# Final norm inside the last MLP, output projection by token tile, gated units in chunk order

## The chip, the cores and the metric

One Trainium2 chip, all eight of its NeuronCores. Each core runs the same program on one of the eight batch rows. The metric is the device time of the slowest core in microseconds. A core has the engines TensorE (PE in the rows; PEld is its weight load), VectorE (DVE), ScalarE (ACT), GpSimd (POOL) and SyncE (SP); POOL and SP mostly start transfers.

## What is computed

Two layers, each a token-mixing sub-layer and an MLP, then a norm. Cut to what matters:

```python
def rmsnorm(x, g):
    r = lax.rsqrt(jnp.mean(x * x, axis=-1, keepdims=True) + EPS)
    return (x * r) * g

for l in range(2):                       # x: (8, 2048, 1024) f32
    h = rmsnorm(x, norm1_g[l]) * (1.0 + sc1) + sh1
    ...                                  # four mixers A, B, C, D -> ys
    # B ends in gated units: y = gelu(...); y * sigmoid(y @ glu_w + glu_b)
    proj = jnp.einsum('blkw,kwd->blkd', ys, w_branch[l])
    gates = jax.nn.sigmoid(h @ w_gate[l] + b_gate[l])
    merged = jnp.einsum('blkd,blkd->bld', gates, proj)
    x = x + g1 * (merged @ w_out[l])
    h2 = rmsnorm(x, norm2_g[l]) * (1.0 + sc2) + sh2
    x = x + g2 * (jnp.square(jax.nn.relu(h2 @ w_ff1[l])) @ w_ff2[l])
return rmsnorm(x, final_g)
```

## The kernel before

A core holds x as `B.xT`: 8 chunks of 128 channels on the partitions, 2048 tokens along the row, in f32. Every engine has a program of its own (`pe_program`, `act_program`, `dve_program`, `pool_program`, `sp_program`), written out by hand; the order in it is the order of execution, and engines meet through counting semaphores (`flag`, `P.wait_ge`). A `join` lets every engine wait until all others have come to the same place.

The merge (`pe_merge`, `act_tile`, `dve_merge`) runs over 128 tiles t: t // 4 = w is a pair of branch and output chunk, t % 4 = tt the token tile of 512. A tile has 8 gate matmuls (L835), 4 projection matmuls (L851), a sigmoid on ACT (L1206) and one or two products on DVE (L1704, L1708). Branches come in the order 0, 3, 1, 2; branch 1 is the SSM mixer, tiles 64 to 95. Its input `B.yk` is loaded from the DRAM buffer `y_d` by `sp_y` (L2148), one load per token tile, each behind the projection four tiles earlier. Side pieces (`pe_side`) lie between the tiles: the gated units in tiles 6 to 12 (L814 on PE, L1237 on ACT, `dve_glu` L1679), the LRU's matmuls (L823) behind its convolution (L1775 on DVE, L1268 on ACT), in layer 0 also modulation rows (L805). The SSM's output lies in chunk order, 8 blocks i of 256 positions k, where a token is 8k + i. `dve_glu` writes its product in token order, so two bf16 values that it writes one after the other lie 8 elements, 16 bytes, apart:

```python
P.e.scalar_tensor_tensor(out=B.ybst[ob % 2].rearrange("p (k i) -> p i k", i=8)[:, 2 * ti:2 * ti + 2, :], ...)
```

The output projection follows: output chunk `do` outside, token tile inside (L884, 32 outputs of 8 matmuls); two weight buffers `B.wob`, two buffers `B.xin` for the old x, reloaded by SP from DRAM, 1 MB each, and the residual on DVE (L1843). Then a join.

The MLP norms its input for token tiles 0 and 1: ACT squares 128x4096 (L960), PE sums over channels with a matrix of ones (`pe_rms`, L541), ACT takes logarithm and exponential (L967, L969), DVE multiplies by chunk (L1386), ACT adds the shift (L975). Then four parts p, two token tiles at a time: 32 outputs of `w_ff1` (L917) with a square on ACT (L1339) and a mask on DVE (L1895), and 16 outputs of `w_ff2` (L930) with the residual on DVE (L1909); within a part the output chunk is outside and the token tile inside. The norms of tiles 2 and 3 lie inside part 1. Layer 0's MLP also carries preparation for layer 1.

After the second MLP and its join comes the final norm, one token tile after the other: square (L1361), sum (L943), root (L1365, L1367), eight products with `final_g` (L1923), 32 transposes of 128x128 f32 (L953) back to token rows, copies out of PSUM by ACT and DVE (L1373, L1930), and four output transfers (L2298) from two buffers.

Two strided reads serve the prediction as rows: L1477 on DVE reads `B.pr[:, :, 1]` and L1065 on ACT reads `ta[:, :, 8]`, both 64 f32 elements 36 bytes apart; L1463 and L1056 have the same shape without a step. L2159 loads 256-byte pieces, 128 to a transfer in the row shown.

## Time and profile before

| | us |
|---|---|
| timed runs | 2934.88, 3141.96, 3181.74 (median 3141.96) |
| profiled execution | 2939.01 |
| its span, slowest core (core 4) | 2937.1 |
| spans of the eight cores | 2906.3 to 2937.1 |
| mean granted TensorE clock | 0.926 to 0.931 of full speed |

The rows further down are of core 4 in the profiled execution. Times in them are microseconds from the start of the span, with ns where marked. A count such as x32 joins instructions of one line that follow each other. The bracket at the end of a row is how long the engine had been idle, and who released it. The clock column is the share of full speed that PE was granted: 1.00 is 2.4 GHz, 0.50 is 1.2 GHz, and values between are means over both.

### The profile page before, as it was taken

How to read it: one execution, taken by the hardware profiler on the slowest of the kernel's cores; microseconds unless marked ns; L12 is line 12 of the kernel's file. 1: busy time of each engine (PE TensorE's matmuls, PEld its weight loads, DVE VectorE, ACT ScalarE, POOL GpSimd, SP SyncE). 2: the span in 40 equal slices, each digit the busy share in tenths (PEclk: the TensorE clock that was granted, in tenths of full speed). 3: DMA queues.
4: the chain of work that ended last, by engine and by line, in shares of the span. 5: the costliest groups of instructions: out<-in, count | busy, mean ns of one | idle time of the engine just before them, and what ended most of it. 6: DMA issues, size and time to landing. Idle time of an engine off the chain costs nothing.

```text
span 2937.1 us, 36195 instructions; the slowest of 8 cores (2906.3 to 2937.1 us)
## 1 busy us (share of the span) xinstructions
PE 2510.1 (85%) x11853; PEld 1140.6 (39%) x11853; DVE 1591.3 (54%) x2064; ACT 1211.3 (41%) x1674; POOL 337.7 (11%) x551
## 2 busy tenths in 40 slices
...
GB/s 256 178 140 136 151 165 60 125 115 138 119 172 162 138 62 102 103 100 70 134 98 177 165 132 103 58 68 35 61 41 83 120 57 87 58 72 70 81 44 107
DMA packets 173478, 318.84 MB, mean 109 GB/s; under 512 B 43816, under 2 KB 95856, under 8 KB 167152
## 3 DMA queue, kind: packets, MB, share of 16 engines
...
q8 instruction: 101, 1.65, 0.2%
q14 instruction: 81, 0.66, 0.1%
...
## 4 chain that ended last, share of the span: by engine, by line
PE 67%; DVE 11%; ACT 8%; DMA 7%; issue 6%; SPq 0%; DVEq 0%; POOL 0%; ACTq 0%; POOLq 0%
PE ps L917 15%; PE ps L930 14%; PE ps L835 12%; PE ps L851 5%; PE ps L819 4%; PE ps L884 3%; DMA arena<-x 2%; PE ps L805 2%; PE ps L680 2%; DVE arena L1386 2%; PE ps L684 2%; ACT arena L975 1%; DVE arena L1679 1%; DMA arena<-adaw 1%; PE ps L594 1%
## 5 line engine op out<-in xcount | busy, mean ns | idle before, releaser
L835 PE MATMUL ps<-arena 128*128 128x512 bf16 x2048 | 494.9, 385 | 4.4 <-DMA arena<-wbr 4.4
L917 PE MATMUL ps<-arena 128*128 128x512 bf16 x2048 | 457.9, 385 | 26.9 <-ACT arena L975 16.9
L930 PE MATMUL ps<-arena 128*128 128x512 bf16 x2048 | 450.7, 381 | 14.4 <-DVE arena L1909 14.4
L1339 ACT ACTIVATE arena<-ps 128x512 f32<-128x512 f32 x256 | 152.7, 598 | 421.5 <-PE ps L917 381.9
L1206 ACT ACTIVATE arena<-ps,arena 128x512 f32<-128x512 f32 x256 | 175.0, 688 | 340.2 <-PE ps L835 338.1
L917 PEld LDWEIGHTS ps<-arena 128*128 128x128 bf16 x2048 | 200.9, 98 | 278.8 <-issue 46.4
L835 PEld LDWEIGHTS ps<-arena 128*128 128x128 bf16 x2048 | 198.7, 98 | 268.8 <-issue 42.0
L930 PEld LDWEIGHTS ps<-arena 128*128 128x128 bf16 x2048 | 199.6, 98 | 260.8 <-issue 23.6
L1895 DVE SCALAR_TENSOR_TENSOR arena<-ps,arena 128x512 bf16<-128x512 f32 x256 | 176.7, 691 | 208.7 <-ACT arena L1339 201.1
L851 PE MATMUL ps<-arena 128*128 128x512 bf16 x1024 | 265.1, 381 | 0.0
L1708 DVE SCALAR_TENSOR_TENSOR arena<-arena,ps 128x512 f32<-128x512 f32 x192 | 131.6, 685 | 243.8 <-PE ps L851 206.4
L1909 DVE SCALAR_TENSOR_TENSOR arena<-ps,arena 128x512 f32<-128x512 f32 x128 | 96.0, 752 | 270.0 <-PE ps L930 269.8
L851 PEld LDWEIGHTS ps<-arena 128*128 128x128 bf16 x1024 | 99.0, 98 | 132.2 <-issue 16.3
L1386 DVE SCALAR_TENSOR_TENSOR arena<-arena 128x512 f32<-128x512 f32 x128 | 90.7, 750 | 103.5 <-ACT arena L969 55.3
L819 PE MATMUL ps<-arena 128*128 128x512 bf16 x512 | 120.9, 378 | 2.1 <-DVE arena L1732 1.2
L884 PE MATMUL ps<-arena 128*128 128x512 bf16 x512 | 111.5, 378 | 3.4 <-DMA arena<-wout 2.3
L1953 POOL DMA_DIRECT2D arena<-adaw x160 | 85.9, 552 | 218.1 <-PE ps L805 182.3
L1942 POOL DMA_DIRECT2D arena<-wgate x64 | 34.7, 543 | 660.0 <-PE ps L851 660.0
L1704 DVE SCALAR_TENSOR_TENSOR arena<-arena,ps 128x512 f32<-128x512 f32 x64 | 44.4, 694 | 116.8 <-PE ps L851 95.6
L960 ACT ACTIVATE arena<-arena 128x4096 bf16<-128x4096 f32 x16 | 57.9, 3618 | 119.2 <-SPq L495 61.3
L1253 ACT ACTIVATE arena<-ps,arena 128x512 f32<-128x512 f32 x128 | 86.3, 686 | 49.8 <-DVE arena L1804 37.6
L594 PE MATMUL ps<-arena 128*128 128x512 bf16 x256 | 70.0, 439 | 36.4 <-ACT arena L982 25.6
...
## 6 DMA issues: line engine op xcount, KB each, us to landing
arena<-adaw POOLq DMA_DIRECT2D x160, 256.0 KB, 4.3
...
arena<-wff POOLq DMA_DIRECT2D x64, 512.0 KB, 7.3
...
arena<-angscr SPq DMA_DIRECT2D x128, 128.0 KB, 5.2
...
```

What stands on the lines that cost most here:

```text
L594: mm = P.e.matmul(banks[2 + i % 3], lhsT=B.wss[l][:, kc, j * 128:(j + 1) * 128], rhs=B.hT[:, kc, tt * 512:(tt + 1) * 512], start=kc == 0, ...
L819: mm = pe.matmul(bank, lhsT=B.wlr[part][:, kc, :], rhs=B.hT[:, kc, tt * 512:(tt + 1) * 512], start=kc == 0, stop=kc == 7)
L835: mm = pe.matmul(gate_bank(t), lhsT=B.wgb[w % 2][:, kc, :], rhs=B.hT[:, kc, tt * 512:(tt + 1) * 512], start=kc == 0, stop=kc == 7)
L851: mm = pe.matmul(proj_bank(t), lhsT=B.wbb[w % 2][:, kc, :], rhs=rhs[:, tt * 512:(tt + 1) * 512], start=kc == 0, stop=kc == 3)
L884: mm = pe.matmul(banks[(4, 5, 2, 0)[i % 4]], lhsT=B.wob[do % 2][:, kc, :], rhs=B.mrg[kc][:, tt * 512:(tt + 1) * 512], start=kc == 0, stop= ...
L917: mm = pe.matmul(banks[2 + g % 3], lhsT=B.w1b[fi % 2][:, kc, fc % 4 * 128:(fc % 4 + 1) * 128], rhs=B.h2[:, kc, t2 * 512:(t2 + 1) * 512], s ...
L930: mm = pe.matmul(banks[5 + o % 2], lhsT=B.w2b[di % 3][:, fc, :], rhs=B.f1[:, fc, t2 * 512:(t2 + 1) * 512], start=fc == 0, stop=fc == 15)
L1206: P.e.activation(out=B.sgt[t % 3], in_=gate_bank(t), func=AF.Tanh, bias=B.pcol[l][:, R_BG + k * 8 + dch:R_BG + k * 8 + dch + 1], scale=0.5 ...
L1339: act.activation(out=B.fsq[g % 2], in_=banks[2 + g % 3], func=AF.Square).then_inc(f_act.sem, f_act.mark(l, g))
L1386: dve.scalar_tensor_tensor(out=R.tmp[c % 2], in0=B.xT[:, c, sl], scalar=B.modA[l][:, a:a + 1], in1=R.rt[tt % len(R.rt)], op0=ALU.mult, op1 ...
L1708: dve.scalar_tensor_tensor(out=B.mtmp[b], in0=B.sgt[t % 3], scalar=1.0, in1=proj_bank(t), op0=ALU.add, op1=ALU.mult).then_inc(m_prod.sem, ...
L1895: dve.scalar_tensor_tensor(out=B.f1[:, fc, t2 * 512:(t2 + 1) * 512], in0=banks[2 + g % 3], scalar=0.0, in1=B.fsq[g % 2], op0=ALU.is_gt, op ...
```

## The change

Four edits.

Final norm: `final_g` comes as a matrix `fg` of 128 x 1024 instead of a column. x is transposed as it is (`pe_last_tr`), and one DVE operation (`dve_last`) takes the transposed block from PSUM, multiplies by the token's root and by `final_g`, and writes to one of four output buffers. The sum over channels has the squares as stationary operand and one column of ones as moving operand (`pe_last_sum`), so the root is a column per token. The norm of token tiles 0 and 1 lies in part 2 of the last MLP, that of tile 2 in part 3; only tile 3's lies behind. In part 3 the token tile is now outside, so its eight `w_ff2` blocks are all held at once (`B.w2z`).

Projection: the token tile is outside, all eight `w_out` blocks are held, `xin` holds 4 chunks of one token tile, and the MLP's norm of tiles 0 and 1 (`B.m_rms`) lies between the projection's outputs. The joins between merge and MLP, and those after the last MLP, are gone; the first MLP weights load after the last gate matmul.

Gated units: `dve_glu` writes in chunk order, contiguous, `y_d[1]` holds that order, `sp_y` fetches from each of the 8 blocks the 64 positions (128 bytes) of a token tile, and the projection matmul of branch 1 reads its 512 columns in the order k, i: neighbours in time lie 64 elements, 128 bytes, apart.

```diff
+    B.xin = [a.rearrange("p (c t) -> p c t", c=4) for a in (words(ut_top + 1024, L), B.a2)]
+    B.wob = [words(at, 512).bitcast(BF16).rearrange("p (k n) -> p k n", k=8) for at in (ut_top + 3072, ut_top + 3584, ut_top + 4100, ut_top + 4612, fixed + 7680, fixed + 8192, fixed + 5632, fixed + 7168)]
+    B.m_rms = Bufs()
+    A.top = gv_top
+    rms_bufs(B.m_rms, 1)
...
+    A.top = fixed + 2048
+    B.fgb = A.f32(D)
     B.osq = A.bf16(8 * 512).rearrange("p (c t) -> p c t", c=8)
...
-    B.yn = A.f32(8 * 512).rearrange("p (c t) -> p c t", c=8)
-    B.otok = [A.f32(D), A.f32(D)]
+    B.otok = [A.f32(D) for _ in range(4)]
+    B.ort = A.f32(16)
...
+        def pe_last_sum(P, tt):
+            P.wait_ge(o_act, "sq", tt, 3)
+            if tt == 0:
...
+            for n4 in range(4):
+                n = tt * 4 + n4
+                for c in range(8):
+                    mm = P.e.matmul(banks[0][:, n:n + 1], lhsT=B.osq[:, c, n4 * 128:(n4 + 1) * 128], rhs=B.onesb[:, 0:1], start=c == 0, stop=c == 7)
+            mm.then_inc(o_pe.sem, o_pe.mark("sum", tt))
+
+        def pe_last_tr(P, i):
+
+            n, cg = (i // 2, i % 2) if i < 24 else (12 + i % 4, i // 28)
+            if last_before(i) is not None:
+                P.wait_ge(o_tok, last_before(i))
+            for c4 in range(4):
+                c = cg * 4 + c4
+                P.wait_ge(f_dve, DEPTH - 1, "x", x_final(n // 4, c))
+                tr = P.e.transpose(out=last_bank(i)[:, c4 * 128:(c4 + 1) * 128], in_=B.xT[:, c, n * 128:(n + 1) * 128], identity=B.ident)
+            tr.then_inc(o_pe.sem, o_pe.mark("tr", i))
+
...
+            for c in (2 * k, 2 * k + 1):
+                P.wait_ge(f_dve, DEPTH - 1, "x", x_final(tt, c))
+            P.e.activation(out=B.osq[:, 2 * k:2 * k + 2, :], in_=B.xT[:, 2 * k:2 * k + 2, tt * 512:(tt + 1) * 512], func=AF.Square).then_inc(o_act.sem, o_act.mark("sq", tt, k))
...
+        def dve_last(P, i):
+
...
+            P.wait_ge(o_act, "rt", n // 4)
+            P.wait_ge(o_pe, "tr", i)
+            if n >= 4:
+                P.wait_ge(o_out[n % 4], n - 4)
+            sl = slice(cg * 512, (cg + 1) * 512)
+            P.e.scalar_tensor_tensor(out=B.otok[n % 4][:, sl], in0=last_bank(i), scalar=B.ort[:, n:n + 1], in1=B.fgb[:, sl], op0=ALU.mult, op1=ALU.mult).then_inc(o_tok.sem, o_tok.mark(i))
...
-                rhs = B.ycst if w >= 24 and kc == 3 else B.yk[:, kc, :]
-                mm = pe.matmul(proj_bank(t), lhsT=B.wbb[w % 2][:, kc, :], rhs=rhs[:, tt * 512:(tt + 1) * 512], start=kc == 0, stop=kc == 3)
+                rhs = (B.ycst if w >= 24 and kc == 3 else B.yk[:, kc, :])[:, tt * 512:(tt + 1) * 512]
+                if BRANCHES[w // 8] == 1:
+                    rhs = rhs.rearrange("p (i k) -> p k i", i=8)
+                mm = pe.matmul(proj_bank(t), lhsT=B.wbb[w % 2][:, kc, :], rhs=rhs, start=kc == 0, stop=kc == 3)
             mm.then_inc(m_mm.sem, m_mm.mark(l, "proj", t))
...
-            for do in range(8):
-                P.wait_ge(wo_in[do % 2], l, do)
-                for tt in range(4):
-                    i = do * 4 + tt
+            for tt in range(4):
+                for do in range(8):
+                    i = tt * 8 + do
+                    P.wait_ge(wo_in[do // 6], l, 5 if do < 6 else 7)
...
-                        mm = pe.matmul(banks[(4, 5, 2, 0)[i % 4]], lhsT=B.wob[do % 2][:, kc, :], rhs=B.mrg[kc][:, tt * 512:(tt + 1) * 512], start=kc == 0, stop=kc == 7)
+                        mm = pe.matmul(out_bank(i), lhsT=B.wob[do][:, kc, :], rhs=B.mrg[kc][:, tt * 512:(tt + 1) * 512], start=kc == 0, stop=kc == 7)
                     mm.then_inc(m_mm.sem, m_mm.mark(l, "out", i))
+                    if tt in (1, 2) and do == 3:
+                        P.wait_ge(m_sig, l, 126)
+                        pe_rms(P, l, 1, tt - 1, B.m_rms)
...
-                join(P, "pe", ("merge", l))
-                pe_rms(P, l, 1, 0, B.f_rms)
-                pe_rms(P, l, 1, 1, B.f_rms)
...
-            for tt in range(4):
-                P.wait_ge(o_act, "sq", tt)
-                for c in range(8):
-                    mm = pe.matmul(banks[0], lhsT=B.onesb, rhs=B.osq[:, c, :], start=c == 0, stop=c == 7)
-                mm.then_inc(o_pe.sem, o_pe.mark("sum", tt))
-                P.wait_ge(o_dve, "yn", tt)
-                for n4 in range(4):
...
-                        for c4 in range(4):
-                            tr = pe.transpose(out=bank[:, c4 * 128:(c4 + 1) * 128], in_=B.yn[:, cg * 4 + c4, n4 * 128:(n4 + 1) * 128], identity=B.ident)
-                        tr.then_inc(o_pe.sem, o_pe.mark("tr", n, cg))
+                            if l + 1 == DEPTH and g in (72, 82):
+                                pe_last_sum(P, (g - 72) // 10)
...
+                        if l + 1 == DEPTH:
+                            if o == 56:
+                                pe_last_sum(P, 2)
+                            for piece in last_pieces(o):
+                                pe_last_tr(P, piece)
+                if l + 1 < DEPTH:
...
+            pe_last_tr(P, 28)
+            P.wait_ge(f_dve, DEPTH - 1, "x", 62)
+            pe_last_tr(P, 29)
+            pe_last_sum(P, 3)
+            P.wait_ge(f_dve, DEPTH - 1, "x", 63)
+            pe_last_tr(P, 30)
+            pe_last_tr(P, 31)
...
+                P.wait_ge(m_x, l, 7)
+                P.wait_ge(mod_add, l, "h")
+                act_rms_sq(P, l, 1, 0, B.m_rms)
+                act_rms_rt(P, l, 1, 0, B.m_rms)
+                act_rms_h(P, l, 1, 0, B.m_rms, B.h2, half, range(3))
+                P.wait_ge(m_x, l, 15)
+                act_rms_sq(P, l, 1, 1, B.m_rms)
+                act_rms_h(P, l, 1, 0, B.m_rms, B.h2, half, range(3, 8))
+                act_rms_rt(P, l, 1, 1, B.m_rms)
+                act_rms_h(P, l, 1, 1, B.m_rms, B.h2, half)
...
-            P.e.scalar_tensor_tensor(out=B.ybst[ob % 2].rearrange("p (k i) -> p i k", i=8)[:, 2 * ti:2 * ti + 2, :], in0=B.sg[i % 2].rearrange("p (i k) -> p i k", i=2), scalar=1.0, in1=B.ygT[:, ob, 2 * ti:2 * ti + 2, :], op0=ALU.add, op1=ALU.mult).then_inc(
+            P.e.scalar_tensor_tensor(out=B.ybst[ob % 2].rearrange("p (i k) -> p i k", i=8)[:, 2 * ti:2 * ti + 2, :], in0=B.sg[i % 2].rearrange("p (i k) -> p i k", i=2), scalar=1.0, in1=B.ygT[:, ob, 2 * ti:2 * ti + 2, :], op0=ALU.add, op1=ALU.mult).then_inc(
...
+            for tt in range(4):
+                for do in range(8):
+                    i = tt * 8 + do
...
+                    P.wait_ge(x_re[i // 4 % 2], l, i // 4)
                     P.wait_ge(m_mm, l, "out", i)
-                    dve.scalar_tensor_tensor(out=B.xT[:, do, sl], in0=banks[(4, 5, 2, 0)[i % 4]], scalar=B.modh[l][:, do:do + 1], in1=B.xin[do % 2][:, sl], op0=ALU.mult, op1=ALU.add).then_inc(m_x.sem, m_x.mark(l, i))
+                    dve.scalar_tensor_tensor(out=B.xT[:, do, sl], in0=out_bank(i), scalar=B.modh[l][:, do:do + 1], in1=B.xin[i // 4 % 2][:, do % 4, :], op0=ALU.mult, op1=ALU.add).then_inc(m_x.sem, m_x.mark(l, i))
+                    if 13 <= i < 21 or 21 <= i < 29:
+                        dve_rms_part(P, l, 1, (i - 13) // 8, B.m_rms, (i - 13) % 8)
...
-                for c in range(8):
-                    fg = B.pcol[DEPTH - 1][:, R_FG + c:R_FG + c + 1]
-                    yn = dve.scalar_tensor_tensor(out=B.yn[:, c, :], in0=B.xT[:, c, full(tt)], scalar=fg, in1=B.ort, op0=ALU.mult, op1=ALU.mult)
...
                             P.wait_ge(f_mm, l, "f1", (fi - 2) * 8 + 7)
+                        else:
+                            P.wait_ge(m_mm, l, "gate", 127)
                         pool.dma_start(out=B.w1b[fi % 2], in_=W["wff1"][p % 2 * 4 + f].rearrange("p (k n) -> p k n", k=8)).then_inc(w1_in[fi % 2].sem, w1_in[fi % 2].mark(l, fi))
...
+                if BRANCHES[nb] == 1:
+                    for c in range(4):
+                        P.e.dma_start(out=B.yk[:, c, tt * 512:(tt + 1) * 512].rearrange("p (i k) -> p i k", i=8), in_=y_d[1, :, c].rearrange("p (i k) -> p i k", i=8)[:, :, tt * 64:(tt + 1) * 64]).then_inc(y_in[tt].sem, y_in[tt].mark(l, nb, c) if c < 3 else y_in[tt].mark(l, nb))
+                    continue
...
+                    if k >= 2:
+                        P.wait_ge(m_x, l, (k - 2) * 4 + 3)
+                    sp.dma_start(out=B.xin[k % 2], in_=xs_d.rearrange("c p t -> p c t")[:, k % 2 * 4:k % 2 * 4 + 4, k // 2 * 512:(k // 2 + 1) * 512]).then_inc(x_re[k % 2].sem, x_re[k % 2].mark(l, k))
...
-            P.wait_ge(o_out[0], 14)
-            P.wait_ge(o_out[1], 15)
+                P.wait_ge(o_tok, 2 * n + 1 if n < 12 else 16 + n)
+                sp.dma_start(out=out_d[n * 128:(n + 1) * 128, :], in_=B.otok[n % 4]).then_inc(o_out[n % 4].sem, o_out[n % 4].mark(n))
```

PE's row at the end of the merge and the start of the MLP, layer 1, as the program has it before. L851 is the projection of a tile, L884 the output projection, L541 the norm's sum, L917 and L930 the two MLP products:

```order
L851 MATMUL ps<-arena 128x512 x4
L884 MATMUL ps<-arena 128x512 x256
L541 MATMUL ps<-arena 128x512 x16
L917 MATMUL ps<-arena 128x512 x256
L930 MATMUL ps<-arena 128x512 x256
```

The same place after the change (L938, L971, L623, L1008 and L1026 are the same five):

```order
L938 MATMUL ps<-arena 128x512 x4
L971 MATMUL ps<-arena 128x512 x96
L623 MATMUL ps<-arena 128x512 x8
L971 MATMUL ps<-arena 128x512 x64
L623 MATMUL ps<-arena 128x512 x8
L971 MATMUL ps<-arena 128x512 x96
L1008 MATMUL ps<-arena 128x512 x256
```

The two sums moved from behind the 256 projection matmuls to behind the 96th and the 160th.

DVE at the same place before: L1843 is the projection's residual, L1386 the norm's product, L1895 and L1909 those of the MLP:

```order
L1719 TENSOR_TENSOR arena<-arena 128x512
L1843 SCALAR_TENSOR_TENSOR arena<-ps,arena 128x512 x32
L1386 SCALAR_TENSOR_TENSOR arena<-arena 128x512 x16
L1895 SCALAR_TENSOR_TENSOR arena<-ps,arena 128x512 x32
L1909 SCALAR_TENSOR_TENSOR arena<-ps,arena 128x512 x16
```

DVE after the change, from the last merge product on (L1939 residual, L1482 norm product):

```order
L1815 TENSOR_TENSOR arena<-arena 128x512
L1939 SCALAR_TENSOR_TENSOR arena<-ps,arena 128x512 x14
L1482 SCALAR_TENSOR_TENSOR arena<-arena 128x512
L1939 SCALAR_TENSOR_TENSOR arena<-ps,arena 128x512
L1482 SCALAR_TENSOR_TENSOR arena<-arena 128x512
```

The 16 norm products alternate with residuals from the 14th residual on; three residuals stand behind the last of them.

PE at the end of the program before, from the last part of the MLP on (L943 is the final norm's sum, L953 its transposes):

```order
L917 MATMUL ps<-arena 128x512 x256
L930 MATMUL ps<-arena 128x512 x256
L943 MATMUL ps<-arena 128x512 x8
L953 MATMUL ps<-arena 128x128 x32
L943 MATMUL ps<-arena 128x512 x8
```

The same after the change (L578 is the final norm's sum, L589 its transposes), up to where the pairs of 16 and 8 repeat:

```order
L1008 MATMUL ps<-arena 128x512 x256
L1026 MATMUL ps<-arena 128x512 x144
L578 MATMUL ps<-arena 128x1 x32
L1026 MATMUL ps<-arena 128x512 x16
L589 MATMUL ps<-arena 128x128 x8
L1026 MATMUL ps<-arena 128x512 x16
L589 MATMUL ps<-arena 128x128 x8
```

Eight transposes each now stand behind the last seven outputs, and behind them only one sum of 32 one-column matmuls and eight more transposes. In part 2 the 16 outputs are each followed by four transposes, and two sums stand between its first products.

## Rows read from the trace of the kernel before

**Rows 1.** The page of the slowest core, parts 1 and 4.
```profile
PE 2510.1 (85%) x11853; PEld 1140.6 (39%) x11853; DVE 1591.3 (54%) x2064; ACT 1211.3 (41%) x1674; POOL 337.7 (11%) x551
...
PE 67%; DVE 11%; ACT 8%; DMA 7%; issue 6%; SPq 0%; DVEq 0%; POOL 0%; ACTq 0%; POOLq 0%
```

**Rows 2.** Busy time by stretch: PE, PEld, DVE, ACT, POOL, clock, DMA, GB/s.
```profile
2787.00:2842.70 55.70, 55.67 (x258) 24.84 (x256) 12.20 (x17) 0.60 (x1) 2.65 (x5) 1.00 0.29 48
2842.70:2937.10 94.40, 36.88 (x160) 26.08 (x160) 33.40 (x49) 29.01 (x28) 0.00 (x0) 0.64 0.22 89
2858.30:2862.00 3.70, 3.66 (x18) 3.69 (x19) 0.69 (x1) 1.20 (x2) 0.00 (x0) 0.50 0.00 1
```

**Rows 3.** Timeline of the tail: start, us, engine, line, operation, [idle before <-releaser].
```profile
2837.76 4.91 PE L930 MATMUL ps<-arena 128*128 128x512 bf16 x22
...
2843.85 3.62 ACT L1361 ACTIVATE arena<-arena 128x4096 bf16<-128x4096 f32 x1 [55.68 <-DVEq L495]
...
2858.34 5.75 PE L953 MATMUL ps<-arena 128*128 128x128 f32 x32 [7.15 <-DVE arena L1923]
```

**Rows 4.** The issues of the output transfers: ns min/median/max, first and last start.
```profile
L2298 SPq DMA_DIRECT2D out<-arena x16: 332/332/338, 2861.2 to 2934.2; - x16
```

**Rows 5.** Timeline, PE between merge and MLP in layer 1.
```profile
2371.17 3.52 PE L541 MATMUL ps<-arena 128*128 128x512 bf16 x8 [6.55 <-ACT arena L960]
...
2386.43 5.92 PE L917 MATMUL ps<-arena 128*128 128x512 bf16 x15 [6.01 <-ACT arena L975]
```

**Rows 6.** Busy time by stretch, from the last wout matmul to full clock, both layers.
```profile
2356.40:2391.50 35.10, 15.00 (x36) 4.72 (x37) 13.56 (x19) 23.02 (x25) 1.06 (x2) 0.66 0.31 61
1035.70:1070.70 35.00, 15.31 (x38) 4.94 (x39) 13.46 (x19) 22.95 (x25) 2.99 (x5) 0.71 0.45 74
```

**Rows 7.** Timeline, PE in the wout phase of layer 1.
```profile
2313.46 7.07 PE L884 MATMUL ps<-arena 128*128 128x512 bf16 x32 [1.13 <-DVE arena L1843]
```

**Rows 8.** Busy time by stretch, gated units and just after, both layers.
```profile
469.00:505.60 36.60, 23.92 (x101) 9.38 (x100) 36.42 (x23) 14.93 (x19) 1.05 (x2) 0.93 0.24 62
505.60:511.40 5.80, 5.79 (x15) 2.15 (x16) 2.43 (x2) 1.95 (x3) 0.00 (x0) 0.55 0.22 90
1857.50:1894.05 36.55, 22.62 (x101) 9.16 (x100) 35.85 (x21) 14.94 (x19) 1.05 (x2) 0.94 0.26 63
1894.05:1900.30 6.25, 6.25 (x16) 2.30 (x17) 2.44 (x3) 1.95 (x3) 0.00 (x0) 0.52 0.21 84
```

**Rows 9.** Timeline, ACT at the end of the gated units in layer 1.
```profile
1892.00 1.90 ACT L1268 ACTIVATE arena<-arena 128x2048 bf16<-128x2048 f32 x1
```

**Rows 10.** Groups by line: busy us, mean ns of one, idle before.
```profile
L1895 DVE SCALAR_TENSOR_TENSOR arena<-ps,arena 128x512 bf16<-128x512 f32 x256 | 176.7, 691 | 208.7 <-ACT arena L1339 201.1 <-DVE arena L1503 4.3 <-DVE arena L1554 1.4
...
L851 PEld LDWEIGHTS ps<-arena 128*128 128x128 bf16 x1024 | 99.0, 98 | 132.2 <-issue 16.3
...
L1679 DVE SCALAR_TENSOR_TENSOR arena<-arena 128x512 bf16<-128x512 f32 x32 | 75.3, 2572 | 0.0
```

**Rows 11.** Single lines, ns min/median/max; L1477 and L1065 read with a step.
```profile
L1477 DVE TENSOR_SCALAR arena<-arena x2: 218/218/219, 32.3 to 1094.3; 128x64 f32<-128x64 f32 x2
...
L1463 DVE TENSOR_SCALAR arena<-arena x2: 197/198/198, 22.0 to 1078.0; 128x64 f32<-128x64 f32 x2
...
L1065 ACT ACTIVATE arena<-arena x2: 300/301/302, 27.8 to 1085.4; 128x64 f32<-128x64 f32 x2
...
L1056 ACT ACTIVATE arena<-arena x2: 242/250/258, 17.6 to 1071.7; 128x64 f32<-128x64 f32 x2
```

**Rows 12.** Transfers: DMA view of stretches, then timeline rows.
```profile
arena<-yscr SPq DMA_DIRECT2D x16, 512.0 KB, 6.0
...
1642.60 3.91 SPq L2159 DMA_DIRECT2D arena<-kscr  x8
...
2089.36 0.52 SPq L2148 DMA_DIRECT2D arena<-yscr  x1
...
2103.22 1.03 PE L851 MATMUL ps<-arena 128*128 128x512 bf16 x4
```

More of the change, by code:

```diff
@@ L324, in plan_sbuf @@
     B.mrg = [words(at, 1024).bitcast(BF16) for at in (top, top + 1024, top + 2048, fixed, fixed + 1024, fixed + 2048, fixed + 3072, ut_top)]
-    B.xin = [words(ut_top + 1024, L), B.a2]
-    A.top = ut_top + 3072
-    B.wob = [A.bf16(8 * 128).rearrange("p (k n) -> p k n", k=8) for _ in range(2)]
+    B.xin = [a.rearrange("p (c t) -> p c t", c=4) for a in (words(ut_top + 1024, L), B.a2)]
[3 more added lines that the diff above has]
+    rms_bufs(B.m_rms, 1)
     A.top = h_top
@@ L486, in emit_program @@
         f_dve = flag("f_dve")
+        w2_spare = [flag(f"w2_spare{i}", 16) for i in range(2)]
         o_pe = flag("o_pe")
         o_act = flag("o_act")
-        o_dve = flag("o_dve")
-        o_out = [flag(f"o_out{i}", 16) for i in range(2)]
+        o_tok = flag("o_tok")
+        o_out = [flag(f"o_out{i}", 16) for i in range(4)]
         def join(P, who, stage):
@@ L570, in pe_prep @@
                 elif l > 0:
[L571 removed]
+                    P.wait_ge(m_x, 0, 31)
                 for h in range(2):
@@ new lines, in pe_program @@
+                    for i in range(16):
+                        do, t2 = out_at(l, p, i)
+                        o, di = p * 16 + i, p * 8 + do
+                        if is_last(l, p) and do >= 3:
+                            P.wait_ge(w2_spare[do // 5], 0, 1 if do < 5 else 2)
+                        else:
+                            P.wait_ge(w2_in[di % 3], l, di)
+                        w2 = B.w2z[do] if is_last(l, p) else B.w2b[di % 3]
+                        if o >= 2:
+                            P.wait_ge(f_dve, l, "x", o - 2)
+                        for fc in range(16):
+                            P.wait_ge(f_dve, l, "f1", (p * 16 + fc) * 2 + t2)
+                            mm = pe.matmul(banks[5 + o % 2], lhsT=w2[:, fc, :], rhs=B.f1[:, fc, t2 * 512:(t2 + 1) * 512], start=fc == 0, stop=fc == 15)
+                        mm.then_inc(f_mm.sem, f_mm.mark(l, "x", o))
+                        if o == 17:
+                            pe_rms(P, l, 1, 2, B.f_rms)
+                        if o == 22:
+                            pe_rms(P, l, 1, 3, B.f_rms)
+                        if l + 1 < DEPTH and i == 0:
+                            pe_prep(P, l + 1, p, 7)
+                        if l + 1 == DEPTH:
[3 more added lines that the diff above has]
+                                pe_last_tr(P, piece)
@@ L969, in act_rms_rt, with act_rms_h @@
             P.e.activation(out=rt, in_=rt, func=AF.Exp, scale=-0.5).then_inc(r_rt.sem, r_rt.mark(l, which, tt))
-        def act_rms_h(P, l, which, tt, R, hT, col):
+        def act_rms_h(P, l, which, tt, R, hT, col, chunks=range(8)):
             off = 24 if which == 1 else 0
-            for c in range(8):
+            for c in chunks:
                 P.wait_ge(r_xn, l, which, tt, c)
```

210 lines of the change are left out of this document (104 added, 106 removed).

## The prediction

> **What bounds the kernel now.** I read the page first: TensorE (PE) is busy 85% of the span and holds 67% of the chain that ended last, while VectorE (DVE) holds 11% and ScalarE (ACT) 8% [rows 1]. So a stretch is worth what PE waits in it, plus what PE loses at the lower of its two clock levels afterwards. From the chain I went to the stretches that the diff touches, with the busy times by stretch and the timeline. Three kinds are open.
>
> The tail: after the last MLP matmul ends at 2842.67 (2837.76 + 4.91) four equal rounds of final norm follow up to 2937.1, 94.4 us, with PE busy for 36.88 of them at a mean granted clock of 0.64 [rows 2, 3]. In a round PE waits for ACT's square of 128x4096 (3.62), sums, waits for ACT's root and eight products on DVE (7.15 idle), and transposes [rows 3].
>
> The step from merge to MLP, in each layer: the same kind of norm stands between the last `wout` matmul and the first MLP matmul, with idle times of 4.88, 6.55, 2.67 and 6.01 us in layer 1, the two longest shown [rows 5]. Both stretches of 35 us have PE at 15 us busy and a clock of 0.66 and 0.71 [rows 6].
>
> The gated units (tiles 6 to 12 of the merge): DVE is busy in 36.42 of 36.60 and 35.85 of 36.55 us, and PE in only 23.92 and 22.62 [rows 8]. DVE's cost there is L1679, a bf16 result written with 16 bytes between elements: 32 in the program, 2572 ns each [rows 10].
>
> **Final norm.** The new tail holds only the last token tile. After the last matmul (T): DVE's residual add, after which ACT starts 1.2 us behind T today (2843.85) [rows 3]; ACT's last square of 128x1024, a quarter of 3.62, say 1.1; 32 sums; two ACT operations on 128x4 at no more than 0.25 each (L1056) [rows 11]; then eight DVE pieces at 0.69 to 0.75 (the like of L1895 [rows 10]), 6 us; then the last output transfer, issued at 2934.2 and landed at the end today, 2.9 us [rows 4]. A one-column sum costs at most its weight load of 98 ns [rows 10]; I take 0.07, 2.2 us. With hand-over the tail is 16 us: 94.4 - 16 = 78 us gone. What it gives back on PE inside the MLP: 112 of the 128 transposes and 96 of the 128 sums. 32 transposes take 5.75 us, of which the first 3.7 run at clock 0.50 and hold 16 to 18 of them [rows 2, 3]; the rest then cost 0.13 us each. At 0.13 that is 14.6 us (24 at 0.21), the sums 6.7: 22 together. ACT's extra squares and DVE's extra pieces are hidden: DVE was busy for 12.20 of 55.70 us in the last stage [rows 2]. Net -56 (bounds -45 and -62).
>
> **Projection by token tile.** The norm of the first two token tiles now runs under the `wout` matmuls: PE needs 1.73 us for one output (8 x 0.216; 0.216 is (7.07 - 4.91)/(32 - 22) [rows 3, 7]), DVE 0.7 for the output and as much for a norm part. ACT's square is done before PE comes to the sum at output 11. The last norm part lies at output 28, so the first MLP matmul finds its input there. Of the 35.1 us in layer 1, 16 sum matmuls (3.5) and 20 MLP matmuls (4.3) remain, so 27 go; layer 0 the same: -54 (bounds -35 and -58; the cover fails if a norm part runs past output 31). The waits of 1.13 for `wout` and DVE in this phase, three of them, go too: -3 [rows 7]. In exchange SP's eight reloads of `xin`, of 1 MB each, share the DMA engines with the MLP's first weights; 0 expected, 10 us a layer at worst.
>
> **Gated units.** With a contiguous result L1679 should cost what L1895 costs, 0.69: 16 x 1.88 = 30 us of DVE a layer, more than PE's idle time of 12.7 and 13.9 us, so PE's waits decide. About 2.1 us a layer stay (ACT's convolution output L1268 behind the last sigmoid, 1.90 long [rows 9]). After it PE ran 5.8 and 6.25 us at clock 0.55 and 0.52 [rows 8], which loses 2.6 and 3.0. Gain 12.7 + 13.9 + 5.6 - 4.2 = 28. If the bf16 result stayed slow, this would be nothing.
>
> **Its price, the moving operand.** 256 of the 1024 L851 matmuls now read their 512 columns 128 bytes apart. No matmul of the trace does so. Below: nothing, since PE may fetch columns ahead. The nearest rows are strided reads of SBUF by other engines, 36 bytes apart: on DVE 64 elements take 218 instead of 198 ns, on ACT 301 instead of 250 [rows 11], so 0.31 and 0.80 ns more an element over a base of 1.10 (691 and 198 ns for 512 and 64) and 0.88 (3.62 us for 4096) [rows 3, 10, 11]. As a ratio that is 1.28 and 1.9; as a rate of the memory 1.41 and 1.68 ns an element. PE takes 0.42 ns a column. The ratio of DVE gives 256 x 0.216 x 0.28 = +16 us, that of ACT +50, the rates +130 and +165. The farthest row is L1679's write, 4.8 ns an element: +570. I take +16, the smallest slope of a read, and the rates as a rival, since these are short instructions of other engines.
> The Trainium skill ("SBUF — State Buffer", section "Door 1: The DMA port swizzle") speaks against this edit: a line is 16 bytes, and a stream whose every access changes line pays for it. [...]
>
> **Reloading branch 1.** Its four loads of 512 KB now come in pieces of 128 bytes, 4096 a token tile. Today such a load lands in 6.0 us; eight loads of 128 pieces each were issued in 3.91 us, so 4096 cost 15.6 at that pace. From the issue to the use there are 13.9 us for the third tile (2089.36 to 2103.22) [rows 12]. Up to 8 us a tile hide; at 15.6 PE would wait some 31 us in a layer. I take 0: there the issue of each small load set the pace, here four instructions carry them.
>
> **Sum.** -56 - 54 - 3 - 28 + 16 = -125. The profiled execution took 2939.0 us (span 2937.1 and 1.9 around it): 2814. The three timed runs are 2934.88, 3141.96 and 3181.74; the forecast stands beside the lowest, like the profile. As a ratio it is 0.957, which on the median 3141.96 would read 3008.
>
> **Rivals.** (1) Strided columns at the memory rate of these reads [rows 11], 1.41 to 1.68 ns: +130 to +165 in place of +16, so 2928 to 2963, no change. For it: DVE and ACT, with different costs without a step, come to rates near each other. Against: PE's weight and column fetches are streams, and nothing shows that they use the same port. (2) Half rate, as ACT's ratio: 2850. (3) The other side: columns at 1.95 ns or more. From there 256 matmuls of 1.0 us cost 201 us, more than the 141 saved plus 59, and the kernel is slower by 2%; at L1679's 4.8 ns it is 3370. For it: that row is the only bf16 stream with such a step in the trace; against: it is a write. (4) The overlap doesn't come: `xin` reloads and the small pieces hold PE up by 60 us or more, 2875 to 2930. The step that could fail is the 6.9 us in which a 1 MB reload must land.
>
> **Numbers.** The forecast (strided columns cost 0 to 30): 0.42, with a range of its own of 2785 to 2835. Rival 2: 0.17; rival 1: 0.24; rival 3: 0.08; rival 4: 0.09. Faster by over 2% (below 2880; 2% is about what a measurement of this kernel tells from no change): 0.42 + 0.17 + 0.04 = 0.63. Within 2%: 0.24 + 0.05 = 0.29. Slower: 0.08. The range takes in the free read at the low end and most of rival 1 at the high end: 2780 to 2950.
>
> **What would show it.** The branch-1 projection matmuls alone, against the other branches': 0.216 or more apart; from 0.43 on, rival 2, from 0.7 on, rival 1. L1679's successor at 0.7 us, and no idle time of PE in tiles 6 to 12. No idle gap of 5 us between `wout` and MLP, and the granted clock 1.00 there. One tail of 15 to 17 us after the last MLP matmul. A wait of PE for the `yscr` loads or for `xin` would be rival 4. I am wrong above all if a column fetch can't keep pace.

## The result and the profile after

The changed kernel takes 2973.43 us (median of four runs, 2972.36 to 2982.53) where the kernel before takes 3042.11 (median of four, 2934.88 to 3181.74). A program on eight cores has a slower state that any kernel falls into in some runs, so ratios compare the other runs alone, for before 2934.88 and 2942.26. The ratio is 1.0125 with a 95% interval of [1.0085, 1.0166]: 1.2% slower, not 4.3% faster; that is less than the 2% within which the prediction calls two times equal, but the interval leaves out 1. The profiled execution took 2982.53, and its slowest core is core 0:

```profile
PE 2665.8 (89%) x11949; PEld 1140.9 (38%) x11949; DVE 1528.1 (51%) x2048; ACT 1205.4 (40%) x1670; POOL 338.5 (11%) x552
...
PE 76%; DVE 6%; DMA 6%; ACT 5%; issue 4%; SPq 2%; POOL 0%; DVEq 0%; ACTq 0%; POOLq 0%
```

Beside core 4 in [rows 1] PE has 155.7 us more busy time and a larger share of the chain that ended last, 76% for 67%. So the loss is work of PE, not waiting. To place it I take core 4 in both traces (span 2937.1 before, 2968.2 after, +31.1) and cut them at the same instructions; the tail starts where the last MLP matmul ends, 2842.67 before and 2953.28 (2949.66 + 3.62) after:

| stretch, core 4, us | before | after | difference |
|---|---|---|---|
| merge, layer 0 | 545.0 | 625.9 | +80.9 |
| last merge projection to first MLP matmul, layer 0 | 77.5 | 58.6 | -18.9 |
| from there to the merge of layer 1 | 765.9 | 756.4 | -9.5 |
| merge, layer 1 | 476.1 | 549.4 | +73.3 |
| last merge projection to first MLP matmul, layer 1 | 78.8 | 58.6 | -20.2 |
| last MLP | 465.3 | 470.0 | +4.7 |
| tail | 94.4 | 14.9 | -79.5 |

All that is lost is lost in the two merges. Busy times by stretch, core 4 after the change: branch 1 of the merge (both layers), the gated units, the stretch behind the last `wout` matmul, the tail. Columns: PE, PEld, DVE, ACT, POOL, granted clock, share and GB/s of DMA.

```profile
697.08:920.26 223.18, 221.84 (x578) 56.03 (x591) 92.01 (x95) 69.49 (x80) 31.67 (x59) 0.89 0.32 81
2132.12:2341.81 209.69, 208.69 (x480) 55.39 (x489) 85.08 (x81) 69.39 (x80) 7.92 (x15) 0.89 0.16 28
...
456.00:491.00 35.00, 34.79 (x159) 15.59 (x161) 20.13 (x25) 18.82 (x28) 2.67 (x5) 1.00 0.31 74
1897.00:1932.00 35.00, 34.84 (x160) 15.55 (x160) 19.61 (x23) 18.82 (x28) 2.66 (x5) 1.00 0.32 76
...
2483.40:2500.00 16.60, 16.49 (x77) 7.47 (x77) 6.46 (x10) 5.39 (x9) 1.07 (x2) 1.00 0.19 40
...
2953.28:2968.20 14.92, 3.37 (x48) 2.34 (x46) 6.11 (x9) 1.53 (x3) 0.00 (x0) 0.67 0.36 143
```

The same view of before, branch 1 in both layers:

```profile
712.40:843.80 131.40, 124.96 (x586) 50.51 (x583) 91.12 (x95) 68.31 (x80) 31.69 (x59) 1.00 0.46 122
2094.20:2209.40 115.20, 107.64 (x491) 47.67 (x489) 83.76 (x81) 67.71 (x80) 7.92 (x15) 0.99 0.24 46
```

Branch 1 grew by 91.8 and 94.5 us. About as many matmuls as before keep PE busy for 222 and 209 us instead of 125 and 108. The gated units have turned from [rows 8] into stretches in which PE waits for nothing (34.79 of 35.00), and PE's clock behind the projection is 1.00 where [rows 6] has 0.66.

The reason stands in PE's timeline of branch 1, core 4 after the change (L938 is the branch's projection, L904 and L920 matmuls of 512 contiguous columns):

```profile
2166.58 1.89 PE L920 MATMUL ps<-arena 128*128 128x512 bf16 x8
2168.30 3.61 PE L938 MATMUL ps<-arena 128*128 128x512 bf16 x4
2171.73 1.91 PE L904 MATMUL ps<-arena 128*128 128x512 bf16 x7
...
2218.20 3.37 PE L920 MATMUL ps<-arena 128*128 128x512 bf16 x8
2221.40 3.60 PE L938 MATMUL ps<-arena 128*128 128x512 bf16 x4
```

Four stepped matmuls take 2171.73 - 2168.30 = 3.43 us, 0.858 us each or 1.68 ns a column; contiguous ones take 0.216. The second pair of rows is from where the clock falls between stepped groups: eight contiguous matmuls take 3.20 us instead of 1.72, and the next four stepped ones, for which the clock is back, take 3.42 (the next matmul starts at 2224.82). The clock column of these two stretches on core 4, and of one stepped group on core 6:

```profile
2218.20:2221.40 3.20, 3.20 (x10) 1.13 (x8) 2.75 (x3) 0.00 (x0) 0.00 (x0) 0.53 0.00 0
2221.40:2224.82 3.42, 3.42 (x5) 0.45 (x4) 0.84 (x1) 3.08 (x3) 0.00 (x0) 0.97 0.00 0
...
2295.85:2299.30 3.45, 3.45 (x5) 0.51 (x4) 1.30 (x1) 0.69 (x1) 0.00 (x0) 0.82 0.55 95
```

So the price of the lower clock falls mostly on the contiguous matmuls behind a stepped group. The group on core 6 (third row) starts at the lower clock: a mean of 0.82 over 3.45 us is 1.2 us at 0.50. It takes 3.45 us where others take 3.43, and 0.6 more would be due if stepped columns followed PE's clock. That fits a read rate that PE waits for, and not PE's own pace; no group of four lies wholly at the lower clock in this trace.

The tail, in the timeline of core 4:

```profile
2949.66 3.62 PE L1026 MATMUL ps<-arena 128*128 128x512 bf16 x15
...
2954.30 1.06 ACT L598 ACTIVATE arena<-arena 128x1024 bf16<-128x1024 f32 x1 [7.66 <-DVE arena L2005]
...
2955.50 0.94 PE L578 MATMUL ps<-arena 128*128 128x1 bf16 x32 [0.41 <-ACT arena L598]
...
2957.34 5.36 DVE L616 SCALAR_TENSOR_TENSOR arena<-ps,arena 128x512 f32<-128x512 f32 x8 [3.14 <-ACT arena L605]
...
2960.81 2.92 SPq L2401 DMA_DIRECT2D out<-arena  x4
```

What the final norm gives back inside the last MLP, and the gated units' product, in groups by line of core 4 (the first two rows from the stretch of the last MLP, the third from the whole span). The ends of these groups overlap what follows them; from their start to the next start on PE eight transposes take 0.87 us and 32 sums 1.02, as the last four rows show once each:

```profile
L589 PE MATMUL ps<-arena 128*128 128x128 f32 x112 | 15.8, 273 | 0.0
...
L578 PE MATMUL ps<-arena 128*128 128x1 bf16 x96 | 2.8, 164 | 0.0
```

```profile
L1775 DVE SCALAR_TENSOR_TENSOR arena<-arena 128x512 bf16<-128x512 f32 x32 | 21.3, 687 | 3.6 <-ACT arena L1331 3.6
```

```profile
2922.90 0.94 PE L578 MATMUL ps<-arena 128*128 128x1 bf16 x32
2923.92 2.32 PE L1026 MATMUL ps<-arena 128*128 128x512 bf16 x10
...
2927.15 1.04 PE L589 MATMUL ps<-arena 128*128 128x128 f32 x8
2928.02 3.62 PE L1026 MATMUL ps<-arena 128*128 128x512 bf16 x16
```

### The profile page after: what moved, and what is told of

It is laid out like the page before. It is cut to its first block, busy times and chain, and to the rows that moved or that the text cites. A ratio compares the mean times of both kernels' runs of the same rounds, so it can differ in the third digit from the quotient of the medians.

```text
span 2981.0 us, 36291 instructions; the slowest of 8 cores (2957.8 to 2981.0 us)
## 1 busy us (share of the span) xinstructions
PE 2665.8 (89%) x11949; PEld 1140.9 (38%) x11949; DVE 1528.1 (51%) x2048; ACT 1205.4 (40%) x1670; POOL 338.5 (11%) x552
## 4 chain that ended last, share of the span: by engine, by line
PE 76%; DVE 6%; DMA 6%; ACT 5%; issue 4%; SPq 2%; POOL 0%; DVEq 0%; ACTq 0%; POOLq 0%
PE ps L1008 15%; PE ps L920 14%; PE ps L1026 13%; PE ps L938 12%; PE ps L904 4%; PE ps L971 4%; PE ps L890 2%; DMA arena<-adaw 2%; PE ps L762 2%; PE ps L766 2%; DMA arena<-x 2%; DVE arena L1482 1%; PE ps L676 1%; ACT arena L1069 1%; PE ps L908 1%
## 5 line engine op out<-in xcount | busy, mean ns | idle before, releaser
L920 PE MATMUL ps<-arena 128*128 128x512 bf16 x2048 | 521.2, 400 | 0.0
L1026 PE MATMUL ps<-arena 128*128 128x512 bf16 x2048 | 454.8, 382 | 14.8 <-DVE arena L2005 14.8
L1008 PE MATMUL ps<-arena 128*128 128x512 bf16 x2048 | 451.9, 382 | 13.0 <-DVE arena L1990 9.5
L938 PE MATMUL ps<-arena 128*128 128x512 bf16 x1024 | 428.3, 543 | 0.0
L920 PEld LDWEIGHTS ps<-arena 128*128 128x128 bf16 x2048 | 205.8, 102 | 317.3 <-issue 109.2
L1008 PEld LDWEIGHTS ps<-arena 128*128 128x128 bf16 x2048 | 199.6, 98 | 258.0 <-issue 22.7
L1026 PEld LDWEIGHTS ps<-arena 128*128 128x128 bf16 x2048 | 199.6, 98 | 256.6 <-issue 24.7
L938 PEld LDWEIGHTS ps<-arena 128*128 128x128 bf16 x1024 | 102.3, 101 | 214.3 <-issue 115.5
L904 PE MATMUL ps<-arena 128*128 128x512 bf16 x512 | 130.0, 399 | 0.7 <-issue 0.3
L1482 DVE SCALAR_TENSOR_TENSOR arena<-arena 128x512 f32<-128x512 f32 x128 | 92.1, 749 | 74.3 <-ACT arena L1069 41.0
L971 PE MATMUL ps<-arena 128*128 128x512 bf16 x512 | 111.5, 378 | 0.0
L1069 ACT ACTIVATE arena<-arena 128x512 bf16<-128x512 f32 x128 | 89.1, 720 | 48.4 <-DVE arena L1482 48.2
L676 PE MATMUL ps<-arena 128*128 128x512 bf16 x256 | 69.2, 435 | 38.0 <-ACT arena L1076 27.3
```

Source lines behind the costliest of these rows:

```text
L904: mm = pe.matmul(bank, lhsT=B.wlr[part][:, kc, :], rhs=B.hT[:, kc, tt * 512:(tt + 1) * 512], start=kc == 0, stop=kc == 7)
L920: mm = pe.matmul(gate_bank(t), lhsT=B.wgb[w % 2][:, kc, :], rhs=B.hT[:, kc, tt * 512:(tt + 1) * 512], start=kc == 0, stop=kc == 7)
L938: mm = pe.matmul(proj_bank(t), lhsT=B.wbb[w % 2][:, kc, :], rhs=rhs, start=kc == 0, stop=kc == 3)
L971: mm = pe.matmul(out_bank(i), lhsT=B.wob[do][:, kc, :], rhs=B.mrg[kc][:, tt * 512:(tt + 1) * 512], start=kc == 0, stop=kc == 7)
L1008: mm = pe.matmul(banks[2 + g % 3], lhsT=B.w1b[fi % 2][:, kc, fc % 4 * 128:(fc % 4 + 1) * 128], rhs=B.h2[:, kc, t2 * 512:(t2 + 1) * 512], s ...
L1026: mm = pe.matmul(banks[5 + o % 2], lhsT=w2[:, fc, :], rhs=B.f1[:, fc, t2 * 512:(t2 + 1) * 512], start=fc == 0, stop=fc == 15)
```

## The experiments

**The step alone.** `rhs_plain` is the changed kernel with

```diff
-                if BRANCHES[w // 8] == 1:
-                    rhs = rhs.rearrange("p (i k) -> p k i", i=8)
```

> The changed kernel with branch 1's projection reading its 512 columns one after the other; the token order is not restored, so branch 1's part of the merge has its tokens permuted. Everything else, the loads in 128-byte pieces too, stays. Theory (the step of the moving operand is the whole loss): the branch-1 matmuls fall from 0.858 to 0.216 us apart, 256 x 0.642 = 164 us, and the 10 us a layer by which the branch-1 stretch is longer still, PE's time at its lower clock, go too: 2973 - 164 - 20 = 2789, range 2780 to 2805. Rival (the reloads in small pieces or the new order around the projection eat a part): 2850 or more, with waits of PE for yscr or xin in the trace.

Measured: 2794.25 at the lowest, 0.9511 of before [0.9449, 0.9572]. The merges take 538.1 and 454.3 us on core 4, 87.8 and 95.1 less than with the step. These 183 us are the whole loss and more. With 256 x 0.642 = 164 of them being the stepped matmuls, 19 are left: the clock around them, less the PE waits that they had covered. The granted clock of branch 1 is 1.00 in layer 0 and 0.95 in layer 1 again.

**The 128-byte pieces.** `plain_loads` leaves the small loads out as well:

```diff
-                if BRANCHES[nb] == 1:
-                    for c in range(4):
-                        P.e.dma_start(out=B.yk[:, c, tt * 512:(tt + 1) * 512].rearrange("p (i k) -> p i k", i=8), in_=y_d[1, :, c].rearrange("p (i k) -> p i k", i=8)[:, :, tt * 64:(tt + 1) * 64]).then_inc(y_in[tt].sem, y_in[tt].mark(l, nb, c) if c < 3 else y_in[tt].mark(l, nb))
-                    continue
```

> As rhs_plain, and the four loads of branch 1 are plain again (1 KB pieces, one transfer a token tile); the tokens of branch 1 are permuted in another way, so the order is again not the reference's. Theory (the 128-byte pieces land in time): the same as rhs_plain within 0.5%, 0.951 of before. Rival (they delay the first tiles of branch 1, as the one wait of 1.3 us for yscr hints): 0.945 or less.

Measured: 0.9515 [0.9479, 0.9551], beside 0.9511. No cost of the pieces is seen, though the intervals would hide some 20 us. The traces are narrower: on core 4 PE waits for these loads once in `rhs_plain`, 1.3 us, and never in `plain_loads`.

**The third edit undone.** `glu_before` writes the gated units as the kernel before does, with the plain loads and the plain moving operand that belong to it, and keeps the other edits (the write alone is shown):

```diff
-            P.e.scalar_tensor_tensor(out=B.ybst[ob % 2].rearrange("p (i k) -> p i k", i=8)[:, 2 * ti:2 * ti + 2, :], ...)
+            P.e.scalar_tensor_tensor(out=B.ybst[ob % 2].rearrange("p (k i) -> p i k", i=8)[:, 2 * ti:2 * ti + 2, :], ...)
```

> The changed kernel with the gated units as before: the product written in token order with 16 bytes between elements, plain loads, plain moving operand. Norm and projection stay changed. Theory: that kernel of 2789 plus the 28 us that the gated units' write costs PE, 2817, range 2800 to 2835, a ratio to before of 0.96. Rival (the overlap of norm and projection gave less than the two traces suggest): 2870 or more.

Measured: 0.9595 [0.9531, 0.9659]; again, on another occasion (`glu_again`), 0.9603 [0.9587, 0.9619]. Norm and projection together are worth 4.0%, 117 us of 2936. The merges take 550.7 and 469.3 us, 12.6 and 15.0 more than in `rhs_plain`: the gated units' write costs 27.6 us.

**The norm alone.** `norm_only` is `glu_before` with the projection's order, its joins and its buffers as before.

> The kernel before with the final norm of the change alone; projection, joins and gated units as before. Theory (stage by stage, the traces give -76.4 for the tail and +18.6 for the transposes and sums now inside the MLP): -58 us, ratio 0.980, range 0.977 to 0.984. Rival (some of the tail's gain came from the projection's part, since the joins went together): 0.987 or more.

Measured: 0.9773 [0.9724, 0.9823]. The 58 us of the expectation (0.980) lie inside the interval; the middle of it is 67. Its -76.4 for the tail was cut 3 us too early, and its +18.6 are busy times that overlap; counted as above the stages give -79.5 + 15.8 = -64 (0.978). The rest of the 117, some 50 to 53, is the projection's, which was not run alone.

**The third edit alone.** `before_glu` is the kernel before with the third edit in its three places (the write, the loads, the moving operand).

> The kernel before with the third edit alone: gated units in chunk order, loads in 128-byte pieces, branch 1's moving operand stepped. Theory (the parts add): +183 for the stepped matmuls and the clock around them, -28 for the gated units, +155 us, ratio 1.053, range 1.045 to 1.060. Rival (part of the stepped matmuls' cost falls on waits that the other edits opened up): 1.035 or less.

Measured: 1.0472 [1.0431, 1.0514], 139 us. The edit is a loss by itself. The parts add roughly: 1.0472 + 0.9603 - 1 = 1.0075 beside 1.0125 measured, with intervals of 0.4% on two of the three numbers. On that chip cores 4 to 7 had less clock than elsewhere already with the kernel before (0.91 to 0.92). The longest spans of cores 0 to 3, at 0.93, are 3083 to 3089 beside 2929 to 2934: a ratio of 1.053, the +155 expected, and with it the parts add to 1.013.

**Which orders cost what.** Two kernels give every output chunk of branch 1 another form of operand, such as

```diff
+                    if form == (0, 1):
+                        rhs = rhs.rearrange("p (k i) -> p i k", i=2)
...
+                    elif form[0] == 1 and form[1] < 5:
+                        run = (2, 4, 8, 16, 32)[form[1]]
+                        rhs = rhs.rearrange("p (i k r) -> p k i r", i=8, r=run)
...
+                    elif form == (1, 6):
+                        out = out.rearrange("p (k i) -> p i k", i=8)
```

> The changed kernel with another form of operand for each of the 8 output chunks of branch 1, so the columns come in orders that the reference does not have; what counts is the distance of the 16 matmuls of each form. Layer 0, bf16 moving operand, bytes between neighbours: 2 (plain), 4, 8, 16, 32, 64, 128, 512. Layer 1: runs of 2, 4, 8, 16, 32 neighbouring elements, the runs 128 bytes apart; then the output in PSUM with 2, 8 and 64 f32 elements between neighbours. Theory (a 16-byte piece is fetched once and its neighbours come with it; a fetch costs 0.858/512 = 1.68 ns): steps of 4 and 8 bytes cost 0.216 and 0.43, from 16 bytes on 0.858, runs of 2 cost 0.43, runs of 4 and more 0.216. Rival (any operand that is not contiguous goes element by element): 0.858 for every step and every run.

> A second table of operand forms, one for each output chunk of branch 1; the columns again come in orders that the reference does not have. Known: 16 bytes between neighbours 0.89 us a matmul, 128 bytes (8 places visited in turn) 0.858, 512 bytes (2 places in turn) 0.485, although every neighbour lies in another 16-byte piece there too. Layer 0, chunks 0 to 7: plain; 2 places in turn 16 bytes apart; 4 places 16 bytes apart; 8 places 16 bytes apart; 4 places 256 bytes apart; 2 places 128 bytes apart; 2 places 32 bytes apart; plain. Theory (PE keeps a few pieces that it has fetched, so the number of places visited in turn decides): 2 places 0.485 at any distance, 4 places between, 8 places 0.858. Rival (the distance decides): 16 and 32 bytes apart cost 0.89 with 2 places as well, and 4 places 256 bytes apart cost 0.485. Layer 1: output runs of 2, 4 and 16 f32 with a step between runs (chunks 1 to 3), chunk 4 the 128-byte step in the moving operand and the 32-byte step in the output together, chunk 5 moving runs of 2 with the stepped output. Theory (the slower side sets the pace, the output's step is 0.42 by element): runs of 2 and more 0.216 to 0.3, chunk 4 0.858, chunk 5 0.43. Rival (the prices add): chunk 4 1.06, chunk 5 0.64.

PE's timeline of `steps`, core 4 (L962 is the projection). Behind each group of four matmuls stands the next instruction; the difference of the starts divided by four is the distance. In order: 4 bytes, 8 bytes, 128 bytes and 512 bytes between neighbours, and runs of 4 elements.

```profile
729.69 1.09 PE L962 MATMUL ps<-arena 128*128 128x512 bf16 x4
730.61 0.59 PE L904 MATMUL ps<-arena 128*128 128x512 bf16 x2
...
744.13 1.98 PE L962 MATMUL ps<-arena 128*128 128x512 bf16 x4
745.93 0.40 PE L908 MATMUL ps<-arena 128*128 128x512 bf16 x1
...
851.24 3.60 PE L962 MATMUL ps<-arena 128*128 128x512 bf16 x4
854.67 1.69 PE L904 MATMUL ps<-arena 128*128 128x512 bf16 x7
...
876.61 2.11 PE L962 MATMUL ps<-arena 128*128 128x512 bf16 x4
878.55 1.68 PE L920 MATMUL ps<-arena 128*128 128x512 bf16 x7
...
2121.96 1.47 PE L962 MATMUL ps<-arena 128*128 128x512 bf16 x4
2123.26 1.90 PE L904 MATMUL ps<-arena 128*128 128x512 bf16 x8
```

In the table, "places in turn" counts the spots in SBUF that the order visits one after the other before it comes back to the neighbour of the first; with 128 bytes between neighbours these are 8, with 512 bytes 2.

| moving operand, bf16 | us a matmul |
|---|---|
| contiguous | 0.216 |
| 4 bytes between neighbours | 0.23 |
| 8 bytes | 0.45 |
| 16, 32, 64, 128 bytes | 0.90, 0.91, 0.855, 0.858 |
| runs of 2, 4, 8, 16, 32 elements, 128 bytes apart | 0.43, 0.325, 0.25, 0.245, 0.225 |
| 2 places in turn, 16, 32, 128 or 512 bytes apart | 0.43, 0.49, 0.485, 0.485 |
| 4 places in turn, 16 or 256 bytes apart | 0.83, 0.86 |
| 8 places in turn, 16 bytes apart | 0.875 |
| **result in PSUM, f32** | |
| 2, 8 or 64 elements between neighbours | 0.42 (0.42 to 0.51 for 2) |
| runs of 2, 4 or 16 elements | 0.216 |
| **both** | |
| 128 bytes in SBUF, 8 elements in PSUM | 0.86 |
| runs of 2 in SBUF, 8 elements in PSUM | 0.43 |

From `steps_two`, the same view: 4 places in turn 16 bytes apart, both streams stepped, and runs of 2 with a stepped result.

```profile
746.32 3.48 PE L963 MATMUL ps<-arena 128*128 128x512 bf16 x4
749.62 0.39 PE L908 MATMUL ps<-arena 128*128 128x512 bf16 x1
...
2154.82 3.61 PE L963 MATMUL ps<-arena 128*128 128x512 bf16 x4
2158.25 0.40 PE L908 MATMUL ps<-arena 128*128 128x512 bf16 x1
...
2169.50 1.90 PE L963 MATMUL ps<-arena 128*128 128x512 bf16 x4
2171.22 1.91 PE L920 MATMUL ps<-arena 128*128 128x512 bf16 x8
```

The first theory holds in most rows: a piece of 16 bytes costs 1.68 ns, and the price is the number of pieces asked for (one, two or four columns in each: 0.86, 0.43, 0.23). It misses at 512 bytes, 0.485 and not 0.858, and where runs of 4 lie apart, 0.325 and not 0.216, so a jump costs something beyond the piece. The second holds in that two places in turn are cheap at any distance and eight are not; that four would lie between was wrong, they cost as much as eight. That the slower side sets the pace and the prices don't add holds in both rows that step both sides.

The Trainium skill ("Advanced Engine Details and Errata", section "Memory Cachelines") names pieces of 16 bytes in SBUF and of 8 bytes in PSUM, asks for two hits in a piece, and wants every two consecutive PSUM elements to be contiguous. The PSUM rows agree to the row: one f32 at a time 0.42, two at a time 0.216. In SBUF two hits (8 bytes between neighbours) are not enough here: 0.45, and it takes four to come near 0.216.

**Order restored by the result's address.** `out_order` leaves the moving operand contiguous and steps the output:

```diff
-                    rhs = rhs.rearrange("p (i k) -> p k i", i=8)
+                    out = out.rearrange("p (k i) -> p i k", i=8)
```

> The changed kernel with the moving operand of branch 1 contiguous (order i, k), and the result written to PSUM with a step, neighbours in time 8 f32 elements (32 bytes) apart, so that it lies in token order. Theory (what costs is a read of SBUF whose columns lie apart): matmuls 0.216 us apart as without any reordering, 2789, within 0.5% of the kernel that reads plainly. Rival (every stepped stream of PE pays the same rate): 0.86 apart and 2973. A third (PSUM pays by its own rate): in between.

Measured: 2830.02 at the lowest, 0.9626 [0.9592, 0.9660]. The third expectation holds: the matmuls are 0.42 apart. In the timeline of core 4 (L939) four take 1.68 us from start to start:

```profile
2113.13 1.88 PE L939 MATMUL ps<-arena 128*128 128x512 bf16 x4
2114.81 0.42 PE L908 MATMUL ps<-arena 128*128 128x512 bf16 x1
```

It is the changed kernel mended, with the reference's order, but it gives back the gated units' gain: 0.9626 beside 0.9595 for `glu_before`.

**Order restored by DVE.** `dve_order` lets PE run contiguous on both sides, and DVE, which multiplies by the gate anyway, reads PSUM with a step:

```diff
-                    rhs = rhs.rearrange("p (i k) -> p k i", i=8)
...
+            proj = proj_bank(t).rearrange("p (i k) -> p k i", i=8) if BRANCHES[nb] == 1 else proj_bank(t)
```

> The changed kernel with branch 1's matmuls contiguous on both sides (chunk order in PSUM); DVE's product with the gate reads PSUM with 64 f32 elements (256 bytes) between neighbours and writes in token order, so the token order is restored there. Theory (the step costs only where the moving operand reads SBUF or the matmul writes PSUM, and DVE has room): as the plain kernel, 0.951 of before, with 0.69 to 0.89 us for the 64 stepped products, DVE about half idle in the branch-1 stretch. Rival (DVE pays by the step as it did for its 16-byte-step write, 2.57 us a product): with the sum of 0.69 it needs 3.3 us a tile where PE needs 2.6, so 45 us more, 0.966 of before.

> The kernel dve_order again, beside glu_before on one chip. Theory (reading PSUM with a step is free, so the gated units' edit is worth its full 27.6 us of PE waits): 0.951 to 0.953 of before, and 0.9% below glu_before on the same chip. Rival (the gain is eaten elsewhere): within 0.3% of glu_before.

> The kernel glu_before again, on the same chip as dve_again. Theory: 0.960 of before. Rival: 0.954 or less, so that the third edit is worth nothing in any form.

Measured: 0.9529 [0.9488, 0.9570]. Side by side on one chip (`dve_again` and `glu_again`) the lowest times are 2788.60 and 2796.67 beside 2817.57 to 2824.61 for `glu_before`, with 2932.02 for the kernel before; the means differ by 2820 - 2793 = 27, the gated units' 27.6. No interval is on record for `dve_again`. The product costs DVE nothing more, in the source view of core 4 (64 of the 192 are stepped, and none is longer than 692 ns):

```profile
L1804 DVE SCALAR_TENSOR_TENSOR arena<-arena,ps x192: 660/690/692, 570.7 to 2239.0; 128x512 f32<-128x512 f32 x192
```

With the other two edits this is the fastest kernel of the study with the reference's output, 4.7% below the kernel before.

## Why the prediction was wrong

The forecast of 2814 and the range up to 2950 were both wrong: the runs lie at 2972 to 2983. One step failed, the price of the stepped moving operand with what it does to the clock, and its first half was named as the doubtful one.

- **The moving operand** was put at +16, from DVE's ratio of 1.28. It cost 256 x (0.858 - 0.216) = 164 us. That is rival 1 at its upper end (1.68 ns an element, +165). The failure was to carry the rows [rows 11] over to PE as a ratio and not as a rate. ACT and DVE have different costs without a step and came near one rate with it, 1.68 and 1.41 ns; PE now stands at 1.68, with a ratio of 4.0. That the three share one limit is argued from these numbers, not shown: the steps differ, 36 bytes in f32 and 128 in bf16, and that PE meets ACT's rate to the digit may be luck. The argument that PE may fetch columns ahead is answered: PE is busy for 221.84 of 223.18 us in branch 1, and the stepped matmuls still follow each other only every 0.858.
- **The clock** around such matmuls was in no case. With the step the granted clock in branch 1 is 0.89, where it was 1.00 and 0.99. On core 4, some 30 groups of seven or eight contiguous matmuls there take about 35 us more than their 1.89 each, and PE's idle time shrinks by 11.7 (6.4 + 7.6 - 1.3 - 1.0). With the 164 that makes some 187, beside 186.3 measured. So rival 1 was too low by some 20 us as well, and since it already reached 2963 by its own bounds, cutting the range at 2950 left part of the likeliest rival outside.
- **Final norm**, -56 forecast: -79.5 in the tail (forecast -78), +15.8 given back (3.0 for the sums and 12.8 for the transposes, from start to next start; forecast 22, since a sum takes 0.03 and not 0.07 and a transpose 0.11 and not 0.13), so -64, a little beyond the bound of -62. The mechanism is right, the price inside the MLP was put too high.
- **Projection**, -57 forecast with the `wout` waits: the stages give -18.9 - 9.5 - 20.2 and, in the last MLP, 4.7 - 15.8 = -11.1, together -59.7; the runs leave 50 to 53. The mechanism is as described: the clock behind the last `wout` matmul is 1.00, and no idle gap is left.
- **Gated units**, -28 forecast: 27.6 by the two runs with and without, L1775 at 687 ns for a forecast of 0.69 us. Right.
- **Small pieces and `xin`**, 0 forecast: 0.9515 beside 0.9511, and one wait of 1.3 us; DVE's residual waits 7.1 us for the reload of x in all, and none of it reaches PE. Right to within a few us; rival 4 falls. The 31 us a layer that the prediction gives for a landing of 15.6 us do not follow from its rows, if the loads of the four tiles land side by side: 15.6 against 13.9 us from issue to use leave 1.7 a tile. They entered no term.
- **Signs to look for**: "from 0.7 on, rival 1" was the test, and 0.858 passes it. The tail is 14.9 us where 15 to 17 was given. With the free read at the low end the forecast would have read 2939 - 141 = 2798, and `rhs_plain` measured 2794 at the lowest.

The sum without the stepped read stood the test: -141 forecast, -144 by the 0.9511 of `rhs_plain`. By the stages of core 4 the final norm gave 8 us more than forecast and the projection 3 more. What made the change a loss is one choice in its third edit, and the same order restored by the next engine costs nothing.
